# Experts: the two units of a gate or up chunk made together, products going to two PSUM banks by turns

## The edit

All three parts of a product over slice k are now made for both units before the next part: the 48 products of a chunk go to the two banks by turns. One wait ahead of the chunk covers both banks, and both units are signalled after the last product. The first chunk of the first expert has a wait on the tokens made by ScalarE.

```diff
-                            for i in range(2):
-                                f = m // 2 * 2 + i
-                                bank = pg[2 * (m % 2) + i]
-                                if f >= 2:
-
-                                    pe.wait_ge(s_t1 if m % 2 == 0 else s_hd, e * NF + f - 1)
-                                for k in range(KD):
-                                    if m == 0:
-                                        pe.wait_ge(s_xlo, e * KD + k + 1)
-                                    ws = slice(k * 256 + i * P, k * 256 + (i + 1) * P)
-                                    mm = product3(pe, bank[:, 0:CAP], w_hi[:, s, ws], w_lo[:, s, ws], x_hi[:, k], x_lo[:, k],
-                                                  k == 0, k == KD - 1)
-                                mm.then_inc(s_u, 1)
+                            banks = (pg[2 * (m % 2)][:, 0:CAP], pg[2 * (m % 2) + 1][:, 0:CAP])
+                            if m >= 2:
+                                pe.wait_ge(s_t1 if m % 2 == 0 else s_hd, e * NF + m // 2 * 2)
+                            elif m == 0 and is_exp(e, 0):
+                                pe.wait_ge(s_h2a, 1)
+                            for k in range(KD):
+                                if m == 0:
+                                    pe.wait_ge(s_xlo, e * KD + k + 1)
+                                for w, x, first, last in ((w_hi, x_hi, k == 0, False), (w_hi, x_lo, False, False),
+                                                          (w_lo, x_hi, False, k == KD - 1)):
+                                    for i in range(2):
+                                        ws = slice(k * 256 + i * P, k * 256 + (i + 1) * P)
+                                        mm = pe.matmul(banks[i], w[:, s, ws], x[:, k], start=first, stop=last)
+                            mm.then_inc(s_u, 2)
```

## The program it belongs to

```python
def expert_choice_ffn(h, w_router, w_gate, w_up, w_down):
    ...
    g, idx = lax.top_k(aff.T, cap)
    xs = xf[idx]
    hid = jax.nn.silu(jnp.einsum('ecd,edf->ecf', xs, w_gate)) * jnp.einsum('ecd,edf->ecf', xs, w_up)
    ys = jnp.einsum('ecf,efd->ecd', hid, w_down) * g[..., None].astype(h.dtype)
    ...
```

## The kernel as it stood

| | |
|---|---|
| median of 3 runs | 3521.16 us (3521.03 to 3522.85) |
| span of the profiled execution (first to last instruction) | 3520.0 us |
| TensorE (PE) busy | 3339.6 us, 95% of the span |
| TensorE weight loads (PEld) | 2831.7 us, 80% |
| VectorE (DVE) busy | 2148.5 us, 61% |
| ScalarE (ACT) busy | 1613.0 us, 46% |
| mean granted TensorE clock | 0.977 of full speed |

### Its profile

How to read it: one execution, slowest core, us unless ns; L and a number is a source line. 1 busy time by engine, 2 the same in 40 slices (tenths; PEclk the granted TensorE clock), 3 DMA queues, 4 the chain that set the end, 5 groups by cost and what they waited for, 6 DMA issues and landing times. The chain is left out here.

```text
span 3520.0 us, 58258 instructions
## 1 busy us (share of the span) xinstructions
PE 3339.6 (95%) x21917; PEld 2831.7 (80%) x21917; DVE 2148.5 (61%) x4025; ACT 1613.0 (46%) x2481; POOL 619.8 (18%) x801
## 2 busy tenths in 40 slices
PE   7999999999999999999999499999999999999992
PEld 5777777677778777787777399999999999999991
DVE  3655555454688888655555766555555655655556
ACT  3656666453444444454454244444444444444443
POOL 1111101341122222042323101001111111111102
PEclk9999999999999999999999599999999999999996
DMA  7544444556555555666665555555555555555577
GB/s 236 170 131 155 150 151 148 171 187 191 175 180 155 160 159 156 188 227 198 210 206 185 206 183 169 166 172 167 166 173 173 173 173 169 166 172 173 167 251 286
DMA packets 540755, 633.07 MB, mean 180 GB/s; under 512 B 82432, under 2 KB 421984, under 8 KB 540576
## 3 DMA queue, kind: packets, MB, share of 16 engines
q1 hardware_dynamic: 492768, 484.99, 42.9%
q0 software_dynamic: 40944, 135.07, 12.1%
q10 hardware_dynamic: 6864, 10.60, 0.8%
HBM read 504.72 MB, written 125.86 MB: 179 GB/s over the span
## 5 line engine op out<-in xcount | busy, mean ns | idle before, releaser
L2989 DVE TENSOR_TENSOR moe_w_lo<-c_w_raw,moe_w_hi 128x2048 fp32r<-128x2048 f32 x192 | 439.7, 2290 | 367.1 <-ACT moe_w_hi L2903 364.6
L111 PE MATMUL moe_pg<-c_parts,moe_w_hi 128*128 128x320 f32 x2048 | 634.4, 310 | 0.7 <-DVE c_parts L3028 0.7
L113 PE MATMUL moe_pg<-c_parts,moe_w_lo 128*128 128x320 f32 x2048 | 632.6, 309 | 0.0
L112 PE MATMUL moe_pg<-c_parts,moe_w_hi 128*128 128x320 f32 x2048 | 632.6, 309 | 0.0
L2903 ACT CAST moe_w_hi<-c_w_raw 128x2048 fp32r<-128x2048 f32 x192 | 364.5, 1898 | 86.9 <-PE moe_pd L3164 73.0
L111 PEld LDWEIGHTS moe_pg<-c_parts,moe_w_hi 128*128 128x128 f32 x2048 | 384.5, 188 | 2.2 <-DVE c_parts L3028 0.9
L112 PEld LDWEIGHTS moe_pg<-c_parts,moe_w_hi 128*128 128x128 f32 x2048 | 384.5, 188 | 0.6
L113 PEld LDWEIGHTS moe_pg<-c_parts,moe_w_lo 128*128 128x128 f32 x2048 | 384.4, 188 | 0.0
L111 PE MATMUL gla_pd<-c_parts,gla_w_hi 128*128 128x512 f32 x640 | 260.1, 406 | 9.7 <-DVE c_parts L1265 5.1
L113 PE MATMUL gla_pd<-c_parts,gla_w_lo 128*128 128x512 f32 x640 | 253.2, 396 | 0.0
L112 PE MATMUL gla_pd<-c_parts,gla_w_hi 128*128 128x512 f32 x640 | 251.6, 393 | 0.0
(11 more groups left out here) (420 smaller groups left out, 7344.0 us busy)
## 6 DMA issues: line engine op xcount, KB each, us to landing
c_w_raw<-in_w_gate_e_dram SPq DMA_DIRECT2D x64, 1024.0 KB, 4.7
c_w_raw<-in_w_up_e_dram SPq DMA_DIRECT2D x64, 1024.0 KB, 4.7
c_w_raw<-in_w_down_e_dram SPq DMA_DIRECT2D x64, 1024.0 KB, 4.9
c_w_raw<-in_w_in_dram SPq DMA_DIRECT2D x80, 512.0 KB, 3.8
c_w_raw<-in_w_in_dram SPq DMA_DIRECT2D x35, 1024.0 KB
mix_sg<-scratch_gate SPq DMA_DIRECT2D x40, 512.0 KB, 5.4
scratch_gate<-gla_sg POOLq DMA_DIRECT2D x79, 256.0 KB, 2.7
c_h_raw<-scratch_hT SPq DMA_DIRECT2D x33, 512.0 KB, 6.9
```

The lines of the kernel that those rows point to most:

```text
L111: pe.matmul(out, w_hi, x_hi, start=start, stop=False)
L112: pe.matmul(out, w_hi, x_lo, start=False, stop=False)
L113: return pe.matmul(out, w_lo, x_hi, start=False, stop=stop)
L2989: dve.tensor_tensor(w_lo[:, m % 2], w_raw[:, m % 2], w_hi[:, m % 2].bitcast(F32), ALU.subtract).then_inc(s_wlo, 1)
```

## Forecast, written ahead of the run

TensorE was taken to bound the expert phase. Zero gain from alternating and 33 waits of 1.17 us, 39 us in all, added to the time before, gave 3560 us, with a range of 3536 to 3570 us.

## On the chip

Change in run time: +1.2%.

The kernel takes 3566.19 us after the change (median of 4 runs, 3560.7 to 3566.3) against 3522.01 us before (median of 4, 3521.03 to 3525.67). The ratio is 1.0123, with a 95% interval of 1.0111 to 1.0135: 44.2 us slower by the medians. The profiled executions span 3564.5 us and 3520.0 us, 44.5 us apart.

What follows compares the result with a forecast made beforehand.

Steps and rivals of the forecast that it cites:

- TensorE bounds the phase, so waits at chunk boundaries add up: Expert phase: gate and up products run back to back, so any TensorE delay at a chunk boundary lengthens the kernel.
- Alternating banks saves nothing: Gate and up products: no cost of using one bank twice in a row, so zero gain for 6,144 products.
- The strongest way to the other side: Gate and up products: steady alternation saves some 13 ns each, net 41 us faster, 3480 us; chance faster 0.10.
- Which boundaries wait, and how many: Up-to-gate chunk boundaries: two of three per expert wait, list sums cover the middle one except in the last expert; 33 waits.
- The size of one wait: At a waiting boundary, hidden product 0 (0.49 us) then silu product 1 (0.48 us) make TensorE 1.17 us late.
- The rest has slack: Delayed sigmoids, casts and splits have several microseconds of slack in each 7 us chunk.

## Afterwards

### Why the prediction was right

**Main cause.** The change is 44.2 us slower because TensorE now waits 33 times for VectorE, some 1.3 us each time with the restart. Both units of a chunk signal at the chunk's end, and a gate chunk starts only when both silu products have been read from its banks; VectorE makes the second silu product after a hidden product that needs the end of the up chunk. With VectorE making both silu products first, the kernel with alternating banks took 3520.77 us against 3522.01 us before. With the alternation undone and the joint wait and late signal kept, it took 3565.85 us.

**TensorE bounds the phase, so waits at chunk boundaries add up: held.** TensorE's idle ahead of the gate and up products went from 0.7 to 37.0 us, and the kernel's span grew by 44.5 us. This adds up to within 0.2 us: 35.6 us is recorded as idle for the silu product, about 7.6 us is lateness that the recorded idle leaves out (33 times 0.23 us: 1.31 us late against 1.08 us recorded), and about 1.5 us is added at the boundaries with list sums.

**Alternating banks saves nothing: held.** Forecast from one turn between banks in the trace before, where the starts stayed 0.147 us apart. With steady alternation they are still 0.147 us apart (six in 0.88 us). The strongest way to the other side, in which steady alternation would save some 13 ns per product (an estimate) and make the kernel 41 us faster, did not happen: with the waits taken away the ratio to before is 0.9996 (0.9987 to 1.0006).

**Which boundaries wait, and how many: held.** An expert has three places where a gate chunk follows an up chunk; at the middle one TensorE first makes the sums for the next expert's token list, except in the last expert. Waits were forecast at the other two in each expert and at the middle one in the last, 33; the list of waits has 33. That the sums would cover the middle one was nearly so: the gate chunk began 1.10 us after them before and 1.23 us now, and with a restart 0.03 us shorter than before that is some 0.1 us in 15 experts, about 1.5 us of kernel time in all.

**The size of one wait: a little too small.** 1.17 us was forecast, from the start of the first hidden product plus the durations of two VectorE products (0.49 and 0.48 us) placed end to end. The errors partly cancel. VectorE starts the second 0.40 us behind the first, not 0.49 us. And two terms were left out: from the end of the silu product to TensorE's first product 0.15 us pass (2403.22 to 2403.37), and the first four products behind the pause take 0.66 us instead of 0.59 us. Measured from start to start it is 1.31 us. 33 x 1.31 + 1.5 = 44.7 us stands against the forecast 39 us and the measured 44.2 us. That, and a median before of 3522.01 us where the forecast started from 3521.16 us, put the median 6 us above the forecast 3560 us, inside the range of 3536 to 3570 us.

**The rest has slack: held in effect, but the slack is smaller than was said.** The forecast gave the later sigmoids and rounding steps several microseconds. They delay hardly any product: with the late signal kept and only VectorE's order changed, TensorE's idle ahead of the products of the high parts is 0.2 us in all, a single wait for a rounded low part. But in that run the low part of the second gate chunk of an expert is ready at 2393.07, 1.87 us before the chunk starts at 2394.94, and that of the first up chunk at 2387.53, some 0.4 us before it starts at 2387.90.

The Trainium skill (TensorE: Matmul & The Clock Gate, "Back-to-back issue gap") says that in a stream of weight loads and matmuls the spacing is set by both, pipelined. In the traces every product has a weight load of its own, recorded with 0.188 us, and neither the bank nor the order moved the 0.147 us between products. No run here shows what part of these 0.147 us the weight load has, so that stays open.

### What to carry to other kernels

When two units are merged under one signal, follow each consumer's order of work: an operation that needed only the first unit may stand behind one that needs the end of the second, and the joint wait then puts it on the critical path. Before reordering products to save a cost between them, look in the trace for a place where the new neighbourhood occurs already; one turn between banks foretold the 0.147 us. If a joint signal is wanted all the same, move what frees the banks ahead of what needs the new results; here, making both silu products ahead of the hidden products gave back the 44 us and no more.

### What the runs showed of the hardware

- Consecutive products of 320 columns start 0.147 us apart whether they accumulate into one bank or into two by turns; with 6,144 of them alternating and the waits taken away, the ratio of the times is 0.9996 (0.9987 to 1.0006).
- A short pause costs TensorE more than its idle time in the trace. The wait is recorded with 1.07 us, but the products behind it run 1.31 us late: its recorded idle begins only where the modelled end of the last product lies (0.31 us after its start, where the next would have started after 0.147 us), and the first four products take 0.07 us longer.
- 33 pauses of this length did not lower the granted clock: from 2030 to 3420 us it is 1.00, the 2.4 GHz level, with them and without, and its mean over the execution is 0.978 with them and 0.977 without.
